# Moving a third channel tile of a depthwise conv from VectorE taps to packed matmuls

### Which function is being tuned?

```python
u_a, u_b = u[..., :c0], u[..., c0:c1]          # u = rmsnorm(x) @ w_in, c0 = 512
hq, hk, hv, hg = ...
def conformer_conv(u_a, u_b, dw_w, dw_b, ln_w, ln_b):
    u = u_a * jax.nn.sigmoid(u_b)
    y = lax.conv_general_dilated(              # y[t, c] = sum_w dw_w[w, c] * u[t - 30 + w, c]
        u, dw_w[:, None, :], window_strides=(1,), padding=[(CONV_WIDTH - 1, 0)],
        dimension_numbers=("NWC", "WIO", "NWC"), feature_group_count=D_CONV)
    y = y + dw_b
    y = layernorm(y, ln_w, ln_b)
    return jax.nn.silu(y)
...
y = jnp.concatenate([y_conv, y_ret], axis=-1) @ w_out   # y_ret: retention of hq, hk, hv, gated by hg
```

### What does the change do?

Tile 1 joins tiles 2 and 3 in the packed matmuls, so there are 192 of them and not 128, and the store and the four loads carry three tiles. The buffer `u4` of the copies grows and moves to the place that the normed memory tokens take later; `w_conv`, the diagonal weights, which GpSimd makes, has three tiles. Tile 0 alone stays on VectorE, with four taps after a fill and not seven, from the first conv fill to the last fill of k.

```diff
-PACKED = (2, 3)
+PACKED = (1, 2, 3)
...
-        u4 = at(67, "u4", len(PACKED) * 4, UW)
-        w_conv = at(76, "w_conv", len(PACKED), 4 * PACKS, 32)
+        u4 = at(51, "u4", len(PACKED) * 4, UW)
+        w_conv = at(67, "w_conv", len(PACKED), 4 * PACKS, 32)
...
-            seen, tap_of = [0] * 4, [0, 0, CW, CW]
+            seen, tap_of = [0] * 4, [CW if t in PACKED else 0 for t in range(4)]
...
                 wait_read(dve, "conv", j)
                 tiles_in[0] = j + 1
-                taps(7)
+                taps(4)
...
             for j in range(4):
                 feed_behind("qk", j)
-                taps(7)
+                taps(4)
```

### What did one profiled run look like?

How to read it: one execution, slowest core, us unless ns; L and a number is a source line. 1 busy time by engine, 2 the same in 40 slices (tenths; PEclk the granted TensorE clock), 3 DMA queues, 4 the chain that set the end, 5 groups by cost and what they waited for, 6 DMA issues and landing times.

```text
span 933.4 us, 16400 instructions
## 1 busy us (share of the span) xinstructions
PE 903.3 (97%) x6848; PEld 816.5 (87%) x6848; DVE 671.3 (72%) x836; ACT 507.1 (54%) x748; POOL 305.0 (33%) x115
## 2 busy tenths in 40 slices
PE   7998999999999999999999999999999999999996
PEld 7988986888888878999999998998999888888885
DVE  4999677888883257668778778876555589999622
ACT  6544637544554356655554675555545466666542
POOL 2000000565565410000000004845785156666542
PEclk9999999999999999999999999999999999999998
DMA  9583453655555545545535444344455365555551
GB/s 358 208 259 119 147 207 123 236 181 183 191 201 193 190 171 180 180 153 177 197 110 182 161 96 175 137 136 136 136 204 181 137 207 190 192 194 186 185 176 45
DMA packets 31801, 163.78 MB, mean 175 GB/s; under 512 B 9169, under 2 KB 10977, under 8 KB 13296
## 3 DMA queue, kind: packets, MB, share of 16 engines
q1 hardware_dynamic: 31664, 162.66, 50.8%
q0 software_dynamic: 64, 0.08, 0.0%
HBM read 161.32 MB, written 1.42 MB: 174 GB/s over the span
## 4 chain that ended last, share of the span: by engine, by line
PE 80%; DVE 12%; ACT 3%; DMA 2%; issue 1%; SPq 1%; DVEq 0%; ACTq 0%
PE ring L1625 27%; PE acc L1703 18%; PE acc L1637 9%; PE ring L1637 9%; PE acc L1638 4%; PE ring L1638 4%; DVE w_lo L1075 3%; PE ring L1656 3%; DVE conv_y L1167 3%; DMA raw<-wstream 2%; PE acc L1883 1%; ACT w_hi L667 1%; DVE y L1127 1%; DVE ret_inv L1241 1%; ACT sq L673 1%
## 5 line engine op out<-in xcount | busy, mean ns | idle before, releaser
L630 POOL TENSOR_TENSOR w_lo<-raw,w_hi 128x1024 fp32r<-128x1024 f32 x100 | 287.7, 2880 | 595.3 <-ACT w_hi L667 595.1
L667 ACT CAST w_hi<-raw 128x1024 fp32r<-128x1024 f32 x284 | 297.2, 1051 | 312.5 <-PE ring L1625 127.8
L1075 DVE TENSOR_TENSOR w_lo<-raw,w_hi 128x1024 fp32r<-128x1024 f32 x184 | 227.7, 1251 | 112.6 <-ACT w_hi L667 102.3
L1625 PE MATMUL ring<-h,w_hi 128*128 128x256 f32 x1408 | 259.2, 286 | 3.5 <-DVE w_lo L1075 1.8
L1625 PEld LDWEIGHTS ring<-h,w_hi 128*128 128x128 f32 x1408 | 220.8, 192 | 7.3 <-issue 6.4
L1625 PE MATMUL ring<-h,w_lo 128*128 128x256 f32 x704 | 199.9, 284 | 1.1 <-issue 1.1
L1625 PEld LDWEIGHTS ring<-h,w_lo 128*128 128x128 f32 x704 | 135.5, 192 | 0.0
L1637 PE MATMUL acc<-h,w_hi 128*128 128x512 f32 x352 | 124.7, 397 | 0.8 <-DVE h L1133 0.8
L1637 PE MATMUL ring<-h,w_hi 128*128 128x512 f32 x352 | 124.2, 396 | 0.0
L1638 PE MATMUL acc<-h,w_lo 128*128 128x256 f32 x352 | 98.2, 279 | 0.0
L1638 PE MATMUL ring<-h,w_lo 128*128 128x256 f32 x352 | 98.2, 279 | 0.0
(11 more groups left out here) (252 smaller groups left out, 1269.9 us busy)
## 6 DMA issues: line engine op xcount, KB each, us to landing
raw<-wstream SPq DMA_DIRECT2D x142, 1024.0 KB, 4.9
toep_t<-toep SPq DMA_DIRECT2D x16, 96.0 KB, 3.2
u<-uconv SPq DMA_DIRECT2D x4, 284.0 KB, 6.5
x<-x_tok SPq DMA_DIRECT2D x2, 512.0 KB, 5.1
mem<-mem_tok SPq DMA_DIRECT2D x1, 1024.0 KB, 11.8
w_ple<-wproj SPq DMA_DIRECT2D x1, 1024.0 KB, 6.9
out_t<-y SPq DMA_DIRECT2D x4, 256.0 KB, 2.2
decay<-decay_tab SPq DMA_DIRECT2D x1, 768.0 KB, 6.4
```

Of the source, the lines that this page charges most:

```text
L630: nc.gpsimd.tensor_tensor(w_lo[:, u % UNITS], unit_of_raw(u), as_f32(w_hi[:, u % UNITS]), ALU.subtract).then_inc(lo_ready["pool"], 1)
L667: nc.scalar.copy(w_hi[:, u % UNITS], unit_of_raw(u)).then_inc(hi_ready, 1)
L1075: V.tensor_tensor(w_lo[:, u % UNITS], unit_of_raw(u), as_f32(w_hi[:, u % UNITS]), ALU.subtract).then_inc(lo_ready["dve"], 1)
L1625: last = mm(dst, w[a], src[:, b, kt], start=n == 0 and i == 0, stop=n == kts - 1 and i == 2)
```

### How long did it take before?

| | |
|---|---|
| time, median of 3 | 934.26 us |
| the profiled execution: time, span | 935.25 us, 933.4 us |
| granted TensorE clock, mean | 0.994 |
| TensorE busy | 903.3 us, 97% of the span |
| VectorE busy | 671.3 us, 72% |
| ScalarE busy | 507.1 us, 54% |
| GpSimd busy | 305.0 us, 33% |
| chain that ended last | TensorE 80%, VectorE 12% (of which the taps of line 1167 are 3%) |
| loads of the shifted copies (u<-uconv) | 4 of 284 KB, median 6.5 us to landing |
| store ahead of them (uconv<-conv_in) | 1 of 288 KB, 7.4 us to landing |

### What was predicted before the run?

TensorE was taken to set the pace, with VectorE also working without a pause in the conv stretch but behind it. 3.5 + 1.2 - 1.7 = 3.0 us more on 934.3 gave about 937 us, range 933.5 to 940.5.

### Did it help?

The kernel needs nearly the same time, 0.32% more.

The kernel after takes 936.88 us (median of 19 runs), the kernel before in the same rounds 934.76 us. The ratio is 1.0032 with a 95% interval of 1.0016 to 1.0048: slower by about 3.0 us, a third of a per cent (2.1 us between the medians).

What follows compares the result with a forecast made beforehand.

Steps and rivals of the forecast that it cites:

- TensorE's added matmuls: Causal conv on TensorE: 64 more packed matmuls beside the 128, all on the path, about 3.5 us more.
- The wait for the copies: TensorE before its packed matmuls: larger loads of the conv's shifted input, issued only 1 to 1.5 us sooner, lengthen its wait 1.2 us.
- What VectorE's relief gives back: Conv to mean: 31 taps (12.7 us) leave VectorE, but little was on the path, so only 1.7 us comes back.
- wait for the last tap: TensorE ahead of the mean's matmuls: its 0.64 us wait for VectorE's last conv tap was counted as coming back.
- the wait behind the mean: After the mean's matmuls: with VectorE early at copying the mean, about 1.1 of TensorE's 1.32 us wait goes.
- The slower side: Shifted copies' loads land 4 us later, not 1.2, and no statistics waits come back: about 941 us; chance of slower 0.20.

### Why was the prediction right, and which of its terms were not?

The main cause of the measured 3.0 us: the third tile makes the store and the four loads of shifted copies half as large again; they land at 67.2 us, and TensorE, which comes at 61.9 us, sits idle for 5.49 us, after which it runs at half clock (0.50) until 72 us. With all bytes, matmuls and taps as in the change, but the packed matmuls put behind a fill of v (and ScalarE's copy of v ahead of theirs), this wait is gone and the kernel takes 931.94 us and not 936.88. With the store and loads of two tiles, and the third packed tile computed from another tile's copies, it takes 932.99 us. So what TensorE takes over is about paid for by what VectorE gives back, and the transfers make the change a loss.

- **The total.** Forecast 937 us, measured 936.88, ratio 1.0032. The direction and the mechanism (TensorE's added matmuls and a longer wait for larger loads, against a small relief) were right. That the number fits so closely is luck: the wait and the relief were each sized at less than half of what the timed runs show, in opposite directions.
- **TensorE's added matmuls, 3.5 us.** Right in the traces: 192 take 10.57 us at full clock, 128 take 7.11. In timed runs the third pack was worth 2.7 us (932.99 with it, 930.25 us without, both with the transfers of two tiles).
- **The wait for the copies, +1.2 us.** Mis-sized. In the profiles it grew by 4.2 us, from 1.31 to 5.49. The forecast had the loads issued 1 to 1.5 us sooner and expected them to land about that wait later. They were issued 3.9 us sooner (50.8 and not 54.7) and the last still landed 2.4 us later; the other 1.7 us is that TensorE came sooner. From first issue to last landing it took 16.4 us and not 10.1. Two causes are in that. With the same few taps and transfers of two tiles it took 11.2 us in one profile and 13.6 in another, with three tiles 14.9 to 16.6 us in four, so the third tile's bytes are some 3.7 us by the means. The other 2 us or so come with transfers of two tiles as well, once they are issued this early; why is not shown.
- **The clock.** No term of the sum had it. With matmuls of no use that bridge the wait, the granted clock stays at 1.00 and the packed matmuls take 10.57 us and not 12.95, so the half clock costs 2.4 us in the trace. That kernel itself took 937.66 us, no less than after, as its filler ran 1.5 us past the landing. A forecast of a longer wait has to ask what the clock does in it. Wait and clock together are worth 3.9 to 4.9 us in timed runs (of the 4.9, 0.8 is another wait that the new order removed), where the forecast had 1.2.
- **What VectorE's relief gives back, -1.7 us.** Mis-sized as well. With the transfers of two tiles and no third pack, so only fewer taps, the kernel takes 930.25 us, 3.9 us under before. The forecast counted 0.64 us of wait for the last tap, and 1.1 us of the wait behind the mean. The first did go. Of the second only 0.36 us went (1.32 to 0.96), as VectorE still copied the mean only behind its low part of the memory tiles, at 97.47 us, 0.9 us after the mean's matmuls had ended. And 0.64 us was too small a reading: in that profiled run TensorE was itself late, by a spell at the half clock at 16 to 20 us. In a second profile of the kernel before, without that spell, the wait for the last tap is 1.8 us, and waits for VectorE's low parts are 0.7 us longer (2.5 against 1.8 us). VectorE works there without a pause from 26 to 91 us, so TensorE's gains turn into waits for it. These come to 2.9 us; the rest of the 3.9 is within its uncertainty.
- **The slower side.** The prediction named loads that land 4 us later and no relief at all as the strongest way to 941 us (its own terms, 934.3 + 3.5 + 4, give 942). The wait did grow by 4.2 us; the total stayed, since the relief was worth more than forecast.

In timed runs the steps from the kernel before to that after are -3.9 (relief), +2.7 (third pack) and +3.9 (transfers, with their wait and clock). Each has an uncertainty of some 2 us. Their sum of 2.7 us against the measured 3.0 proves nothing, as they are differences along one path.

What stays open: at the first retention scores the profile of after is 7.1 us behind that of before, and still 7.0 at 284 us; at the end it is 1.7 us. About 1.8 us of the difference is a spell at the half clock at 464 us, which both profiles of the kernel before have and none of the other six. Another 2.3 us are the wide matmuls of the second block, which took 399 ns in one run and 391 in the other. The remaining 1.3 us are not accounted for. The matmuls' pace moves between executions of the same kernel. Late spells stand elsewhere in two of the other six (at 576 to 584 us with the packed matmuls behind v, at 568 to 576 and 736 to 744 us without the third pack), but whether the one at 464 us belongs to the order before isn't settled.

### What carries over to other kernels?

When work moves to another engine, its operands must get there too: look at when they land, not only at what the engine's instructions take. Here the whole loss went (931.94 us) with a change of order that gave TensorE a fill of other work while the loads were on their way. When an engine is brought behind other work like this, look for its consumer's queue as well, as putting the packed matmuls behind v alone (936.34 us) only changed the wait for the loads into one of 3.45 us for ScalarE's copy of v. And one profile's short wait for an engine that never pauses is no bound on what its relief is worth: any delay ahead of it hides some of that wait (0.64 us in one profile of the same kernel, 1.8 in the next).

### What did the runs show of the hardware that was not expected?

- From 54 to 64 us after, the DMA engines' share was full while they moved half of what they did from 64 to 66 us before:

```profile
64.00:66.00 2.00, 1.10 (x21) 0.84 (x25) 2.00 (x5) 1.21 (x2) 0.00 (x0) 1.00 1.02 418
54.00:64.00 10.00, 7.88 (x66) 7.67 (x64) 7.08 (x10) 4.51 (x6) 0.00 (x0) 1.00 1.08 210
```

  The first row is before, the second after: 418 GB/s at a share of 1.02, and 210 GB/s at 1.08. The copies' rows are 1,136 bytes each, at starts shifted by 4 bytes, and each load fills 32 partitions; the weight slots' rows are 8 KB and fill all 128. Which of these matters was not tried. On starts, the Trainium skill, "DMA: Bandwidth & Descriptors", "How a descriptor splits into AXI transactions", says that a read which does not start 256B-aligned fetches bytes that go unused; no run here shows that part by itself.
- Behind an idle stretch of 3.45 us (ScalarE's copy of v, with the packed matmuls behind v) the clock fell as well, to 0.57 from 84 to 88 us. The spells are not in every execution: from 14 to 16 us TensorE was busy for 0.14 to 0.47 us in all eight profiles, and the clock fell behind it in five and stayed at 1.00 in three. With that spell TensorE came to the packed stretch at 63.2 to 63.6 us, without it at 61.9 to 62.8, and so met other waits.
- The wide matmuls (128x512) ran at 391, 394 or 399 ns in different stages and executions at a granted clock of 1.00 throughout. The second block's stage of 22 fills took 124.1 us at 399 ns and 121.8 at 391, a difference as large as most terms here. What sets the pace is not shown.
